# Mixer slices from a second layout of the input, row factors spread by a product with ones, neighbour sums on VectorE

### What does this kernel compute?

```python
def pool_mixer(h, w, scale):            # windows 2, 4, 8, 16; one for each quarter of the 1024 channels
    ...
        lo = jnp.maximum(t - win // 2, 0)
        hi = jnp.minimum(t + win // 2, S)
        ...
        mean = (jnp.take(csg, hi, axis=1) - jnp.take(csg, lo, axis=1)) / cnt
        outs.append(mean - hf[:, :, sl])
    d = jnp.stack(outs, axis=2).astype(h.dtype)
    y = jnp.einsum('bsgc,gce->bsge', d, w).reshape(B, S, D)
    return y * scale

def sqrelu_mlp(h, w_up, w_down):        # D = 1024, F = 4096
    a = jax.nn.relu(jnp.einsum('bsd,df->bsf', h, w_up))
    return jnp.einsum('bsf,fd->bsd', a * a, w_down)

# one layer, over a sequence of 2048 rows and one of 512
x = x + pool_mixer(rms_norm(x, g_mix), pool_w, pool_scale)
x = x + sqrelu_mlp(rms_norm(x, g_mlp), w_up, w_down)
y = rms_norm(x, g_fin)
```

### Which lines change?

The host hands over a second copy of the input, `x_turned`, with channels on partitions and the halo rows at either end; each window's slice is loaded from it into `xt`, and the transposes on TensorE, the scaled rows and the copies out of PSUM go. The row factors now have to lie along the columns: VectorE multiplies the identity by them (`set_diag`), TensorE multiplies a matrix of ones by these diagonals behind the second product of step 3 (`spread_rs`, five f32 matmuls a group), ScalarE copies the result to `rs_b`, and GpSimd multiplies each slice by it. The neighbour sums move from GpSimd to VectorE (`window_sum`, `scale_ends`). The pooled product is written to the banks of `mix_ps`, which the transposes leave, and no longer to the ring; it stands behind the step's fourth up tile and no longer ahead of it, and VectorE adds it to the rows in one operation at the end of the step. The bodies of removed functions are left out of the diff; they stand in the listing above.

```diff
             at += 1
-            if k == P7 and n < STEPS and pooled_window(n) is not None:
-                for half in range(2):
-                    turns[(*pooled_window(n), half)] = at
-                    at += 1
     return turns
-
-
-def pooled_window(n):
...
         xr = sb("xr", [P, TT, D])
-        xh = sb("xh", [2 * HALO, D])
-        xw = sb("xw", [P, NORMS, WC])
-        ht = sb("ht", [P, CT, HT])
+        halo_room = sb("halo_room", [P, D])
+        xt = sb("xt", [P, 2, CT, HT])
+        rs_b = sb("rs_b", [P, HT])
         end_scale = sb("end_scale", [P, WINDOWS, CT, 2, HALO])
...
-        def window_sums(engine, eng, w, ht, room, done_sem, done):
...
         @block.sync
...
+            def load_turned(m, w):
+                v = WINDOWS * (m - 1) + w
+                if v >= 2:
+                    sp.wait_ge(diff_done, v - 1)
+                sp.dma_start(xt[:, w % 2, :, :], x_turned[m - 1, w]).then_inc(xt_in[w % 2], 16)
             def load_pool_w(m, w):
-                before = (m, w - 1) if w > 0 else (m - 1, WINDOWS - 1)
-                if (*before, 1) in TURN:
-                    sp.wait_ge(ring_full, TURN[(*before, 1)] + 1)
+                if WINDOWS * (m - 1) + w > 0:
+                    sp.wait_ge(pool_full, WINDOWS * (m - 1) + w)
                 sp.dma_start(pw_slot[:, :, :, :].rearrange("p s c e -> p (s c e)").bitcast(f32),
...
                     load_ends(g + 1)
+                    load_turned(g + 1, 0)
+                    load_turned(g + 1, 1)
                     load_pool_w(g + 1, 0)
...
                     load_pool_w(g + 1, s - WINDOW_STEP + 1)
+                if mixes and WINDOW_STEP <= s < WINDOW_STEP + WINDOWS - 2:
+                    load_turned(g + 1, s - WINDOW_STEP + 2)
                 if is_boundary(n):
...
-            def norm_rows(m, w):
...
-            def keep_turned(m, w):
...
-            def keep_turned_halos(m, w):
...
+            def keep_rs(m):
+                act.wait_ge(rs_spread, SPREADS * m)
+                if m > 1:
+                    act.wait_ge(xt_scaled, CT * WINDOWS * (m - 1))
+                nc.scalar.copy(rs_b[:, HALO:HALO + GT], mix_ps[:, 0, :]).then_inc(rs_b_done, 1)
+                nc.scalar.copy(rs_b[:, 0:HALO], mix_ps[:, 1, 0:HALO]).then_inc(rs_b_done, 1)
+                nc.scalar.copy(rs_b[:, HALO + GT:HT], mix_ps[:, 1, HALO:2 * HALO]).then_inc(rs_b_done, 1)
...
                 act.wait_ge(diff_done, WINDOWS * (m - 1) + w + 1)
+                if w > 0:
+                    act.wait_ge(pool_full, WINDOWS * (m - 1) + w)
                 nc.scalar.copy(dt_hi[:, :, :], sums[w % 2][:, :, HALO:HALO + GT]).then_inc(dt_hi_done, 1)
...
             def mixed_stats(m):
-                act.wait_ge(ring_read, TURN[(m, WINDOWS - 1, 1)] + 1)
+                act.wait_ge(pool_read, WINDOWS * m)
                 for j in range(TT):
...
                 windows = mixes and 0 <= w < WINDOWS
-                if windows:
-                    keep_turned(g + 1, w)
                 activate(4 * n)
...
                 split_w(q0 + 4)
-                if windows:
-                    keep_turned_halos(g + 1, w)
+                if mixes and s == WINDOW_STEP:
+                    keep_rs(g + 1)
                 if mixes and s == MIXED_STEP:
...
                     row_stats(g + 1)
-                if windows:
-                    split_pooled(g + 1, w)
                 if mixes and s == MIXED_STEP:
...
                 split_a(q0 + 6)
+                if windows:
+                    split_pooled(g + 1, w)
                 split_w(q0 + 7)
...
                 split_w(q0 + 8)
-                if mixes and 0 <= s - STATS_STEP < WINDOWS:
-                    norm_rows(g + 1, s - STATS_STEP)
                 activate(4 * n + 3)
...
             def add_pooled(m, w):
-                c = slice(w * WC, (w + 1) * WC)
-                for half in range(2):
-                    r = TURN[(m, w, half)]
-                    rows = xr[:, 2 * half:2 * half + 2, c]
-                    dve.wait_ge(ring_full, r + 1)
-                    nc.vector.tensor_tensor(rows, ring_pair(r)[:, :, 0:WC], rows, ALU.add).then_inc(ring_read, 1)
+                rows = xr[:, :, w * WC:(w + 1) * WC]
+                dve.wait_ge(pool_full, WINDOWS * (m - 1) + w + 1)
+                nc.vector.tensor_tensor(rows, mix_ps[:, :, :].rearrange("p b (i c) -> p (b i) c", c=WC), rows,
+                                        ALU.add).then_inc(pool_read, 1)
+            def set_diag(m):
+                dve.wait_ge(rs_x_done, m)
+                if m > 1:
+                    dve.wait_ge(rs_spread, SPREADS * (m - 1))
+                nc.vector.memset(ones, 1.0).then_inc(diag_done, 1)
+                nc.vector.tensor_tensor(rs_diag[:, 0:GT].rearrange("p (j t) -> p j t", t=P),
+                                        ident[:, :].unsqueeze(1).to_broadcast([P, TT, P]),
+                                        rs_x[:, 0:TT].unsqueeze(2).to_broadcast([P, TT, P]),
+                                        ALU.mult).then_inc(diag_done, 1)
+                nc.vector.tensor_scalar(rs_diag[:, GT:GT + 2 * HALO], ident[:, 0:2 * HALO], rs_x[:, TT:NORMS], None,
+                                        ALU.mult).then_inc(diag_done, 1)
...
+            def window_sum(m, w, level):
+                if level > w:
+                    return
+                src, dst = xt[:, w % 2, :, :] if level == 0 else sums[(level - 1) % 2], sums[level % 2]
+                before = SUM_STEPS[WINDOWS] * (m - 1) + SUM_STEPS[w] + level
+                shift, first = 2 ** level, HALO - 2 ** w
+                n = GT + 2 ** (w + 1) - 2 * shift
+                to = 2 ** w if level == w else 0
+                if level == 0:
+                    dve.wait_ge(xt_scaled, CT * (WINDOWS * (m - 1) + w + 1))
+                    if WINDOWS * (m - 1) + w > 0:
+                        dve.wait_ge(dt_lo_done, WINDOWS * (m - 1) + w)
+                else:
+                    dve.wait_ge(summed, before)
+                nc.vector.tensor_tensor(dst[:, :, first + to:first + to + n], src[:, :, first:first + n],
+                                        src[:, :, first + shift:first + shift + n], ALU.add).then_inc(summed, 1)
+            def scale_ends(m, w):
+                ends_of = sums[w % 2][:, :, HALO:HALO + GT].rearrange("p c (a b) -> p c a b", b=HALO)
+                both = ends_of[:, :, 0:GT // HALO:GT // HALO - 1, :]
+                dve.wait_ge(ends_in, 16 * m)
+                dve.wait_ge(summed, SUM_STEPS[WINDOWS] * (m - 1) + SUM_STEPS[w + 1] - 1)
+                nc.vector.tensor_tensor(both, both, end_scale[:, w, :, :, :], ALU.mult).then_inc(summed, 1)
             def subtract_own(m, w):
...
                 s = sums[w % 2][:, :, HALO:HALO + GT]
-                nc.vector.scalar_tensor_tensor(s, s, 0.5 ** (w + 1), ht[:, :, HALO:HALO + GT],
+                nc.vector.scalar_tensor_tensor(s, s, 0.5 ** (w + 1), xt[:, w % 2, :, HALO:HALO + GT],
                                                ALU.mult, ALU.subtract).then_inc(diff_done, 1)
...
                     split_w(q0 + P4)
+                if windows and w > 0:
+                    window_sum(g + 1, w, 0)
+                    window_sum(g + 1, w, 1)
                 split_wu(4 * n + 3)
...
                 if windows:
-                    subtract_own(g + 1, w)
-                    split_pooled(g + 1, w)
+                    if w == 0:
+                        window_sum(g + 1, w, 0)
+                    window_sum(g + 1, w, 2)
+                    window_sum(g + 1, w, 3)
                 split_wu(4 * n + 4)
...
                     split_a(q0 + P2)
+                if windows:
+                    scale_ends(g + 1, w)
+                    subtract_own(g + 1, w)
+                if n > 0:
                     evict(q0 + P7)
+                if windows:
+                    split_pooled(g + 1, w)
                 sum_w(n, P5)
...
                 split_a(q0 + NP + P1)
-                if windows:
-                    add_pooled(g + 1, w)
                 split_w(q0 + NP + P5)
...
                     evict(q0 + P2)
+                if windows:
+                    add_pooled(g + 1, w)
+                if g < LAST and s == STATS_STEP:
+                    set_diag(g + 1)
                 split_a(q0 + NP + P5)
...
-            def next_sums(m, w):
...
+            def scale_turned(m, w):
+                v = WINDOWS * (m - 1) + w
+                slot = xt[:, w % 2, :, :]
+                pool.wait_ge(xt_in[w % 2], 16 * (v // 2 + 1))
+                pool.wait_ge(rs_b_done, 3 * m)
+                for c in range(CT):
+                    nc.gpsimd.tensor_tensor(slot[:, c, :], slot[:, c, :], rs_b[:, :], ALU.mult).then_inc(xt_scaled, 1)
...
                 if g < LAST and 0 <= s - WINDOW_STEP < WINDOWS:
-                    next_sums(g + 1, s - WINDOW_STEP)
+                    scale_turned(g + 1, s - WINDOW_STEP)
                 if g < LAST and s == MIXED_STEP:
...
```

(83 more changed lines are left out.)

### What did one profiled run look like?

One profiled execution on the slowest core, in us unless ns is written; L12 is line 12 of the kernel. 1 busy time (PEld: TensorE's weight loads), 2 busy tenths in 40 slices (PEclk: granted clock), 3 DMA queues, 4 the chain that ended last, 5 costly groups with the idle time before them and its releaser, 6 DMA issues.

```text
span 1788.4 us, 20968 instructions
## 1 busy us (share of the span) xinstructions
PE 1756.3 (98%) x8156; PEld 1461.8 (82%) x8156; DVE 1122.7 (63%) x1178; ACT 761.4 (43%) x1186; POOL 158.7 (9%) x139
## 2 busy tenths in 40 slices
PE   8999999999999999999999999999999999999996
PEld 8888887778888888888888888888888888888885
DVE  6678888786555564765555647645556575445447
ACT  6556554554343335344333344343333543233232
POOL 4000112001001120010011200000112010000001
PEclk9999999999999999999999999999999999999998
DMA  7597766668856665668666555776665657666654
GB/s 266 218 348 281 265 252 242 245 263 326 307 212 224 223 224 212 247 242 295 243 223 223 213 212 204 280 295 223 224 224 212 235 205 273 240 223 239 233 202 163
DMA packets 80902, 432.67 MB, mean 242 GB/s; under 512 B 8860, under 2 KB 10780, under 8 KB 42916
## 3 DMA queue, kind: packets, MB, share of 16 engines
q1 hardware_dynamic: 57764, 347.44, 52.6%
q10 hardware_dynamic: 23040, 83.90, 13.8%
HBM read 360.00 MB, written 71.30 MB: 241 GB/s over the span
## 4 chain that ended last, share of the span: by engine, by line
PE 89%; DVE 6%; ACT 1%; DMA 1%; issue 1%; POOL 1%; ACTq 0%; SPq 0%; POOLq 0%; DVEq 0%
PE up_ps L1169 16%; PE up_ps L1171 16%; PE up_ps L1170 16%; PE ring_ps L1188 13%; PE ring_ps L1190 13%; PE ring_ps L1189 13%; DVE m_acc L832 1%; PE ring_ps L1213 1%; DVE w_slot L765 1%; PE ring_ps L1215 1%; PE ring_ps L1214 1%; DVE a_slot L773 1%; PE mix_ps L1198 1%; DVE wu_lo L756 1%; DMA wd_raw<-w_down 1%
## 5 line engine op out<-in xcount | busy, mean ns | idle before, releaser
L756 DVE TENSOR_TENSOR wu_lo<-wu_raw,wu_hi 128x1024 fp32r<-128x1024 f32 x158 | 195.8, 1239 | 579.7 <-ACT wu_hi L496 579.7
L1169 PE MATMUL up_ps<-h_hi,wu_hi 128*128 128x512 f32 x1280 | 501.4, 392 | 0.6 <-DVE h_lo L897 0.6
L1171 PE MATMUL up_ps<-h_hi,wu_lo 128*128 128x512 f32 x1280 | 498.5, 389 | 0.0
L1170 PE MATMUL up_ps<-h_lo,wu_hi 128*128 128x512 f32 x1280 | 498.5, 389 | 0.0
L533 ACT ACTIVATE a_raw<-up_ps 128x512 f32<-128x512 f32 x160 | 95.3, 596 | 509.0 <-PE up_ps L1171 509.0
L832 DVE TENSOR_TENSOR m_acc<-ring_ps,m_acc 128x1024 f32<-128x1024 f32 x245 | 298.6, 1219 | 18.8 <-PE ring_ps L1190 18.4
L1188 PE MATMUL ring_ps<-w_slot,a_slot 128*128 128x512 f32 x760 | 296.8, 391 | 1.1 <-DVE m_acc L832 1.1
L1190 PE MATMUL ring_ps<-w_slot,a_slot 128*128 128x512 f32 x760 | 295.9, 389 | 0.0
L1189 PE MATMUL ring_ps<-w_slot,a_slot 128*128 128x512 f32 x760 | 295.7, 389 | 0.0
L1171 PEld LDWEIGHTS up_ps<-h_hi,wu_lo 128*128 128x128 f32 x1280 | 240.2, 188 | 50.5
L1169 PEld LDWEIGHTS up_ps<-h_hi,wu_hi 128*128 128x128 f32 x1280 | 240.3, 188 | 49.4 <-DVE h_lo L897 1.2
(11 more groups left out here) (136 smaller groups left out, 1642.2 us busy)
## 6 DMA issues: line engine op xcount, KB each, us to landing
w_slot<-w_cache SPq DMA_DIRECT2D x134, 1024.0 KB, 5.1
w_more<-w_cache SPq DMA_DIRECT2D x90, 1024.0 KB, 5.1
wu_raw<-w_up ACTq DMA_DIRECT2D x160, 512.0 KB, 3.2
w_cache<-w_slot SPq DMA_DIRECT2D x56, 1024.0 KB, 4.9
wd_raw<-w_down SPq DMA_DIRECT2D x16, 1024.0 KB, 8.7
xr<-x SPq DMA_DIRECT2D x20, 512.0 KB, 7.6
out<-m_acc SPq DMA_DIRECT2D x20, 512.0 KB, 5.6
pw_slot<-pw_cache SPq DMA_DIRECT2D x16, 512.0 KB, 4.3
```

The source lines that it names most:

```text
L756: nc.vector.tensor_tensor(wu_lo[:, u % FT, :, :], wu_raw[:, u % FT, :, :], wu_hi[:, u % FT, :, :].bitcast(f32), ALU.subtract).then_inc(wu_ ...
L1169: nc.tensor.matmul(o, hi, h2_hi[:, d, :], start=(d == 0), stop=False)
L1170: nc.tensor.matmul(o, hi, h2_lo[:, d, :], start=False, stop=False)
L1171: last = nc.tensor.matmul(o, lo, h2_hi[:, d, :], start=False, stop=(d == DT - 1))
```

### How long did it take before?

| | |
|---|---|
| median time of three runs | 1790.03 us |
| profiled execution | 1790.22 us, its span 1788.4 us |
| granted TensorE clock | 0.996 of full speed |
| TensorE (PE) busy | 1756.3 us, 98% |
| VectorE (DVE) busy | 1122.7 us, 63% |
| ScalarE (ACT) busy | 761.4 us, 43% |
| GpSimd (POOL) busy | 158.7 us, 9% |
| moved by DMA | 432.67 MB, 242 GB/s |
| DVE, PE, POOL busy in 270 to 315 us, around the fourth window of the first group | 40.33, 43.79, 10.84 of 45 us |
| the same in 500 to 545 us, a window step of the second group | 26.21, 45.00, 2.47 of 45 us |
| eviction into `m_acc` of 128x1024 (L832) | 1219 ns in the mean |
| transposes of the halo rows (L1205) | 32, 6.1 us busy together |

### What did the forecast say?

The prediction took TensorE, busy for 98% of the span, as the bound: 1790.0 - 17.6 (transposes) + 3.2 (spread products) - 4.0 (ring waits) = 1771.6, called 1772 us, range 1762 to 1783.

### What happened to the run time?

Run time went down by 1.3%.

The kernel takes 1767.17 us, the median of four runs (1766.60 to 1767.54), against 1790.81 us before, the median of four. The ratio is 0.9866 with a 95% interval of 0.9848 to 0.9883, so 21 to 27 us are gained. The profiled execution took 1766.6 us, with a granted TensorE clock of 0.997.

What follows compares the result with a forecast made beforehand.

Steps and rivals of the forecast that it cites:

- The sign: Whole kernel: faster by over 0.2%, chance 0.91; within 0.05, slower 0.04.
- the main mechanism: TensorE, 16 window steps: busy 98% of the span, so work leaving it shortens the end directly if VectorE keeps up.
- ten transposes a window: TensorE, window steps: eight window transposes cost 0.88 us and two halo transposes 0.22 us; removal saves 17.6 us over 16 windows.
- The new products that spread the row factors: TensorE, once a group: five small f32 products add 0.8 us a group, 3.2 us in all four groups.
- The ring: Pooled products on TensorE: no longer taking ring turns, they lose most of 5.7 us waiting for VectorE's evictions; 4 us counted.
- The sums on VectorE: VectorE gains ten sums a group, 1.22 us each, largely paid back in the first group as GpSimd's sums stop stretching it.
- The way to a slower kernel: VectorE's sums delay evictions and splits, holding TensorE back 1.5 us every window; products' new place adds more: 1796 us; slower: 0.04.

### Why was the prediction right, and where two terms were mis-sized?

The prediction said faster by 18 us, 1772 us, range 1762 to 1783 us; the kernel took 1767.17 us. The sign, the range and the main mechanism held; two terms of the sum had the wrong size.

**The main cause: ten transposes a window left TensorE, which sets the end.** The prediction took 17.6 us for them, from starts on TensorE. With ten transposes a window put back as work that nobody reads, the changed kernel takes 1783.59 us and not 1767.17 us: 16.4 us, the larger part of the gain. TensorE was 98% busy on either side of the change, and of what the transposes cost by their starts, some 17.7 us, only 1.3 us by the medians, or 2.4 us by the late starts of TensorE that went with them, had filled time in which it would have waited for VectorE anyhow.

**The new products that spread the row factors were taken too low.** The prediction had 3.2 us for four groups, from a row in which eight f32 matmuls took 1.06 us. Each f32 product is two instructions in the trace, so five products are ten, and they hold TensorE for 1.03 us in each group, 4.1 us in all.

**The ring was taken too low, and this is the step that failed.** For taking the pooled products out of the ring of PSUM banks that they shared with the down products the prediction counted 4 us, most of the 5.7 us in which TensorE stood idle before them for VectorE's evictions. With only the pooled product moved out of the ring, and all else as before, the kernel takes 1780.41 us against 1790.19 us: 9.8 us. The waits list holds only time in which the engine was idle. It holds 5.7 us, and by their starts the first halves of the pooled products came 6.2 us late in the first group; 5.4 us of this went in that run, where the prediction counted 4 us. What it left out were the pooled products themselves, which take 63.2 us by their starts before and 59.3 us with this move alone: 3.9 us in two parts that no wait shows. In 15 of the 16 windows the second half also waited for the eviction of the pair of banks that it took over, so briefly that the lengths of neighbouring matmuls cover it: starts 0.16 and 0.23 us apart instead of 0.12 us, some 2.5 us in all. And behind the longest wait, 4.0 us in the first group's fourth window, most of that window's products started 0.21 us apart, with a granted clock of 0.51 from 321 to 324 us: some 1.5 us.

The parts add up: 16.4 us less 4.1 us plus 9.8 us are 22.1 us, of the 23.6 us between the medians; the rest is smaller than the interval of the ratio.

**The sums on VectorE.** The prediction held that ten sums a group would be largely paid back on VectorE, since GpSimd no longer stretches its operations. VectorE's busy time indeed grows by only 7.7 us, though it has taken on 40 sums of some 1.23 us; the split of the summed activations, which is one of the stretched operations, falls in the mean from 838 to 682 ns over 160 calls. In the first group, where VectorE has the least room, its operations in the window steps were 16.2 us longer in all than the shortest of their kind and are 3.9 us longer after the change, which pays for ten sums there. The groups show this, that of the kernel before first, then that of the changed kernel with GpSimd's multiplies below:

```profile
L773 DVE TENSOR_TENSOR a_slot<-s_sum,a_slot 128x512 fp32r<-128x512 f32 x160 | 134.1, 838 | 3.4 <-ACT a_slot L525 3.4
```

```profile
L747 DVE TENSOR_TENSOR a_slot<-s_sum,a_slot 128x512 fp32r<-128x512 f32 x160 | 109.1, 682 | 3.4 <-ACT a_slot L515 3.4
...
L1143 POOL TENSOR_TENSOR xt<-xt,rs_b 128x528 f32<-128x528 f32 x32 | 51.4, 1630 | 370.8 <-DMA xt<-x_turned 275.5 <-ACT rs_b L545 95.2
```

The sums' move is not what brings the gain, but it keeps it. While the ring alone was changed and GpSimd still made the sums, 9.8 us came off and 0.8 us of lateness stayed at the pooled products. Once the transposes are gone and VectorE has less time for each step, GpSimd's sums beside its multiplies cost 6.3 us: with them put back the changed kernel takes 1773.45 us, and TensorE waits up to 2.6 us for one split in the first group. I had expected at most 3 us of that run and was wrong. In that run GpSimd has multiplies and sums, and lengthens VectorE's operations in the first group by 25.6 us where it was 16.2 us in the kernel before; how much of the 6.3 us comes from this, and how much from the missing transposes, is not shown. How much the sums alone on VectorE would change in the kernel before, and whether the products' new place behind the fourth up tile matters, was not tried.

**The way to a slower kernel** was that the sums delay evictions and splits on VectorE and hold TensorE back by 1.5 us in every window. It did not happen: from 60 to 340 us TensorE has a single wait of 0.7 us. In the first group VectorE is busy for 42.08 of the 45 us from 270 us on, so there is little room left there.

### What carries over to other kernels?

Read a wait on a pipelined engine from the distances of its starts, not from the idle time alone: here a pair of banks that was taken over while its eviction still ran cost 0.15 us and more in each turn, and no row of the waits showed it. A small product that shares a ring with the main products puts TensorE behind their evictions; give it banks of its own if there are any. Work taken off the limiting engine shortens the time that the others have as well, so look for the next engine that has to keep up, here VectorE in the first group, and relieve it in the same change.

### What did the runs show of the hardware?

GpSimd slows some of VectorE's operations and leaves others alone. In the changed kernel GpSimd's four multiplies run from 162.54 to 170.55 us; VectorE in that stretch:

```profile
163.08 1.71 DVE L791 TENSOR_TENSOR s_sum<-a_raw 128x512 f32<-128x512 f32 x1
164.72 2.35 DVE L739 TENSOR_TENSOR w_slot<-t_sum,w_slot 128x1024 fp32r<-128x1024 f32 x1
166.99 2.35 DVE L730 TENSOR_TENSOR wu_lo<-wu_raw,wu_hi 128x1024 fp32r<-128x1024 f32 x1
169.27 1.21 DVE L806 TENSOR_TENSOR m_acc<-ring_ps,m_acc 128x1024 f32<-128x1024 f32 x1
```

The two splits with both inputs in SBUF take 2.35 us where 1.22 us are usual, while the eviction, with one input in PSUM, takes its usual 1.21 us though GpSimd is still at work. The Trainium skill, page "SBUF — State Buffer", section "SBUF: two separate sides", says of the ports that VectorE and GpSimd share: "The shared pair is an **exclusive lock**, not a bandwidth split", for VectorE operations with two SBUF inputs against GpSimd operations that read SBUF. The rows agree as to which operations are slowed and which is not; whether the ports are locked or shared they do not tell.

A stall of TensorE can cost more than its length. In the kernel before it stood still for 4.0 us before 320.49 us, and then the pooled products started 0.21 us apart and not 0.12 us until 323.80 us, with a granted clock of 0.51 from 321 to 324 us: at 1.2 GHz instead of 2.4 GHz, some 1.5 us lost. In the changed kernel with its sums back on GpSimd TensorE stood still for 2.6 us before 293.20 us, and then seven matmuls started 0.43 us apart and not 0.23 us, with a granted clock of 0.72 and 0.71 in the two windows of 3 us: part of that time at 1.2 GHz, 1.4 us lost. It does not follow on each stall: in the changed kernel TensorE was idle for 2.9 us before 368.78 us, and the granted clock was 1.00 in the windows from 365 to 374 us.
